# Seven block products for 16 of the down projection's 22 chunks, and a paced queue of weight sums

## The edit

Sixteen of `down`'s 22 K chunks (four groups of four) now go through the seven products, as 28 chunks of 12 matmuls; the other six stay as they were. `down` thus has 34 weight chunks in place of 22. GpSimd's queue makes weight sums for `down` too (16 transfers more), one transfer in flight at a time, each also waiting for TensorE to have reached a given chunk: one every two chunks for `down`'s, from the first `up` chunk, then one every three chunks for `m2`'s. The weights in DRAM are laid out in quarters by the host ahead of the launch.

```diff
-WEIGHTS = [... ("down", 22), ...
+WEIGHTS = [... ("down", 34), ...
...
+GROUPS = {"down": 4, "m2": 8}
+SEVEN = {n: [(kind, g) for g in range(k) for kind in ("r1", "r2", "t11", "r3")]
+         + [(kind, g) for g in range(k) for kind in ("t12", "r4", "t22")] for n, k in GROUPS.items()}
...
         for j in self.feat("up", 2 * NF1):
             self.step("up", j // 2, j % 2)
             self.out(("up", j), "up_y", j + 1)
+            if j % 8 == 7 and j < 8 * GROUPS["down"]:
+                self.combine("down", "r1", j // 8)
+                self.combine("down", "r3", j // 8)
             if j == 17:
                 self.step("first", "down")
         self.pump()
         self.step("rows", "ln3")
-        self.tok_full("down", NF1)
+        self.seven("down")
         self.step("warm", 2)
         self.step("eps")
-        self.boundary_two("down", NF1)
+        self.boundary_two("down", NK["down"])
...
-            def taken():
-                q.wait_ge(S["mm"], CHUNK0["m2"] + 30)
+            def taken(name):
+                q.wait_ge(S["mm"], CHUNK0[name] + 4 * GROUPS[name] - 2)
+                q.wait_ge(S["up_h"], NF1)
                 for t in range(2):
-                    e.copy(vs[:, t, :], bank_of("m2", INTO["r2"][t])[:]).then_inc(S["taken"])
+                    e.copy(vs[:, t, :], bank_of(name, INTO["r2"][t])[:]).then_inc(S["taken"])
...
-                    if n == "m2":
-                        kind, g = TIMES[SEVEN[c][0]], SEVEN[c][1]
-                        if kind in sums:
-                            q.wait_ge(S["sums"], SUMS[kind])
-                        w = (sums[kind] if kind in sums else quarter(kind))[g]
+                    if n in SEVEN and c < len(SEVEN[n]):
+                        kind, g = TIMES[SEVEN[n][c][0]], SEVEN[n][c][1]
+                        if (n, kind) in sums:
+                            q.wait_ge(S["sums"], 16 * (8 * (g // 2) + 5 + "abcd".index(kind) + (16 if n == "m2" else 0)))
+                        w = (sums[n, kind] if (n, kind) in sums else quarter(n, kind))[g]
+                    elif n == "down":
+                        w = d["W_down"][c - len(SEVEN[n]) + 16]
                     else:
                         w = d["W_" + n][c]
...
-            q.wait_ge(S["mm"], CHUNK0["up"] + 1)
-            done = 0
-            for name, w in (("a", "s11"), ("b", "s12"), ("c", "s22"), ("d", "s21")):
-                for part in range(4):
-                    e.dma_start(long_rows(sums[name], part), long_rows(quarter(w), part),
-                                max_dma_last_dim=8192).then_inc(S["sums"], 16)
-                done += 64
-                q.wait_ge(S["sums"], done)
-            for name, w in (("a", "s12"), ("b", "s22"), ("c", "a"), ("d", "c")):
-                for part in range(4):
-                    e.dma_start(long_rows(sums[name], part), long_rows(sums[w] if w in sums else quarter(w), part),
-                                accum_op=ALU.add, max_dma_last_dim=8192).then_inc(S["sums"], 16)
-                done += 64
-                q.wait_ge(S["sums"], done)
+            n = 0
+            for block, pace in (("down", 2), ("m2", 3)):
+                start = 0 if block == "down" else -14
+                for part in range(GROUPS[block] // 2):
+                    for name, w in COPIES:
+                        q.wait_ge(S["mm"], CHUNK0["up"] + start + pace * n + 1)
+                        if n:
+                            q.wait_ge(S["sums"], 16 * n)
+                        e.dma_start(long_rows(sums[block, name], part), long_rows(quarter(block, w), part),
+                                    max_dma_last_dim=8192).then_inc(S["sums"], 16)
+                        n += 1
+                    for name, w in ADDS:
+                        q.wait_ge(S["mm"], CHUNK0["up"] + start + pace * n + 1)
+                        q.wait_ge(S["sums"], 16 * n)
+                        added = sums[block, w] if w in "ac" else quarter(block, w)
+                        e.dma_start(long_rows(sums[block, name], part), long_rows(added, part), accum_op=ALU.add,
+                                    max_dma_last_dim=8192).then_inc(S["sums"], 16)
+                        n += 1
```

More of the change, by code:

```diff
@@ L33 @@
 WEIGHTS = [("tokv", 8), ("in_a", 17), ("kv_k", 8), ("kv_v", 8), ("out1", 8),
-           ("xq", 8), ("xo", 8), ("up", 44), ("down", 22), ("in2_c", 4), ("in2_a", 2), ("in2_v", 2), ("in2_d", 2), ("in2_b", 10),
+           ("xq", 8), ("xo", 8), ("up", 44), ("down", 34), ("in2_c", 4), ("in2_a", 2), ("in2_v", 2), ("in2_d", 2), ("in2_b", 10),
            ("out2", 8), ("m1", 32), ("m2", 56)]
@@ L47 @@
 CHUNK0 = {n: CHUNKS.index((n, 0)) for n, _ in WEIGHTS}
-SEVEN = ([(kind, g) for g in range(8) for kind in ("r1", "r2", "t11", "r3")]
-         + [(kind, g) for g in range(8) for kind in ("t12", "r4", "t22")])
+GROUPS = {"down": 4, "m2": 8}
+SEVEN = {n: [(kind, g) for g in range(k) for kind in ("r1", "r2", "t11", "r3")]
+         + [(kind, g) for g in range(k) for kind in ("t12", "r4", "t22")] for n, k in GROUPS.items()}
 TIMES = {"r1": "a", "r2": "c", "t11": "s11", "r3": "b", "t12": "s21", "t22": "d", "r4": "s22"}
 INTO = {"r1": (5, 7), "r2": (1, 3), "t11": (0, 2), "r3": (4, 6), "t12": (0, 2), "t22": (4, 6), "r4": (1, 3)}
+TAKEN = {"down": 0, "m2": 4}
 QUARTERS = ["s11", "s12", "s21", "s22"]
-SUMS = {"a": 384, "b": 384, "c": 448, "d": 512}
+COPIES = (("a", "s11"), ("b", "s12"), ("c", "s22"), ("d", "s21"))
+ADDS = (("a", "s12"), ("b", "s22"), ("c", "a"), ("d", "c"))
 M2_TILES = [2, 3, 0, 1]
@@ L1045, in mixer_two, with combine, seven @@
         self.boundary("out2", 8, norm)
-    def combine(self, kind, g=0):
+    def combine(self, name, kind, g=0):
         self.combined += 1
[L1049 to L1054, removed]
+        self.combined_at[name, kind, g] = self.combined
+        self.step("combine", name, kind, g)
+    def seven(self, name):
+        n, last = NK[name], 4 * GROUPS[name] - 1
         def x_from(i):
-            kind, g = SEVEN[i]
+            kind, g = SEVEN[name][i] if i < len(SEVEN[name]) else ("", 0)
             if kind in ("r2", "r4"):
-                self.combine(kind, g)
-            self.step("x_from", "m2", i)
-            self.x_split("m2", i)
+                self.combine(name, kind, g)
+            self.step("x_from", name, i)
+            self.x_split(name, i)
         for kind in ("r1", "r2", "t11", "r3"):
             for b in INTO[kind]:
-                self.fill("m2", b)
+                self.fill(name, b)
         for i in range(1, 7):
@@ L1069, in seven @@
             self.need()
-            self.step("seven", i)
+            self.step("seven", name, i)
             self.used += 1
-            if i == 29:
-                self.step("taken")
-            if i == 30:
+            if i == last - 2:
+                self.step("taken", name)
+            if i == last - 1:
                 for kind in ("v", "w"):
                     for t in range(2):
-                        self.combine(kind, t)
-            if i == 31:
-                self.step("seed")
+                        self.combine(name, kind, t)
+            if i == last:
+                self.step("seed", name)
                 for kind in ("c22", "c21"):
                     for t in range(2):
-                        self.combine(kind, t)
+                        self.combine(name, kind, t)
             self.pump()
@@ L1093, in mlp @@
             if k % 4 == 3:
-                self.combine("r1", k // 4)
-                self.combine("r3", k // 4)
+                self.combine("m2", "r1", k // 4)
+                self.combine("m2", "r3", k // 4)
             if k == 8:
@@ L1100, in mlp @@
         self.step("rows", "pl")
-        self.seven()
+        self.seven("m2")
         self.step("warm", 4)
@@ L1137 @@
 FULL = ["out1", "xo", "down", "out2", "m2"]
-NK = {"out1": 8, "xo": 8, "down": NF1, "out2": 8, "m2": len(SEVEN)}
+NK = {"out1": 8, "xo": 8, "down": len(SEVEN["down"]) + NF1 - 16, "out2": 8, "m2": len(SEVEN["m2"])}
 FIRST = {"out1": 1, "xo": 2, "down": 3, "out2": 4, "m2": 5}
@@ L1292, in build_program, with t_of, seven_x @@
         rs = [tiles(more[:, g, :], 2) for g in range(6)] + [tiles(reg(92 + 2 * g, 512), 2) for g in range(2)]
+        hidden = {"down": hid1, "m2": hid2}
         vs, ws = tiles(sq, 2), tiles(sq2, 2)
-        def t_of(which, g):
+        def t_of(name, which, g):
             i, j = int(which[1]) - 1, int(which[2]) - 1
-            return hid2[:, 4 * g + 2 * j:4 * g + 2 * j + 2, 256 * i:256 * i + 256]
-        def seven_x(i):
-            kind, g = SEVEN[i]
+            return hidden[name][:, 4 * g + 2 * j:4 * g + 2 * j + 2, 256 * i:256 * i + 256]
+        def seven_x(name, i):
+            kind, g = SEVEN[name][i]
             if kind == "r3":
-                return t_of("t21", g)
-            return t_of(kind, g) if kind[0] == "t" else rs[g]
+                return t_of(name, "t21", g)
+            return t_of(name, kind, g) if kind[0] == "t" else rs[g]
```

(112 more changed lines are left out.)

## The program it belongs to

```python
D_FF = 256 * ((8 * D_MODEL // 3 + 255) // 256)      # 2816 = 22 chunks of 128
def conv_ffn(x, w_up, conv_w, conv_b, w_down):
    u = causal_dwconv(x @ w_up, conv_w, conv_b)
    g, val = jnp.split(u, 2, axis=-1)
    return (jax.nn.gelu(g) * val) @ w_down          # (512 x 2816) @ (2816 x 1024)
...
x = layer_norm(ALPHA * x + h, ln3_g[l], ln3_b[l])
```

## The kernel as it stood

| quantity | value |
|---|---|
| time, median of 2 | 1262.05 us (1261.78 to 1262.31) |
| profiled execution: time / span | 1262.98 / 1261.1 us |
| PE busy | 1245.6 us, 99%, 6278 matmuls |
| DVE / ACT busy | 816.9 us (65%) / 608.6 us (48%) |
| granted TensorE clock, mean | 0.997 |
| DMA | 186.77 MB, mean 148 GB/s |
| GpSimd's DMA queue | 33.56 MB, 10.3% of 16 engines' span |
| chain that ended last | PE 84%, DVE 3%, ACT 1% |

### Profiler output for the unedited kernel

One profiled execution on the slowest core, in us unless ns is written; L12 is line 12 of the kernel. 1 busy time (PEld: TensorE's weight loads), 2 busy tenths in 40 slices (PEclk: granted clock), 3 DMA queues, 4 the chain that ended last, 5 costly groups with the idle time before them and its releaser, 6 DMA issues.

```text
span 1261.1 us, 15999 instructions
## 1 busy us (share of the span) xinstructions
PE 1245.6 (99%) x6278; PEld 1046.1 (83%) x6278; DVE 816.9 (65%) x1179; ACT 608.6 (48%) x1022; POOL 28.8 (2%) x40
## 2 busy tenths in 40 slices
PE   9999999999999999999999999999999999899997
PEld 9877898898888888888888898778898888788785
DVE  5878877675577555555633488878574443577785
ACT  4666644354446444444422364577443422365563
POOL 0000000000001010110000000000000000000000
PEclk9999999999999999999999999999999999999999
DMA  8455446422238979996433143222243333256562
GB/s 252 150 166 184 134 135 205 128 73 69 90 105 296 338 255 244 238 235 185 159 89 98 51 127 96 84 67 94 90 134 100 101 100 101 100 183 200 166 203 98
DMA packets 53889, 186.77 MB, mean 148 GB/s; under 512 B 5780, under 2 KB 13460, under 8 KB 49464
## 3 DMA queue, kind: packets, MB, share of 16 engines
q1 hardware_dynamic: 48776, 151.82, 37.6%
q0 software_dynamic: 4608, 33.56, 10.3%
q10 hardware_dynamic: 432, 0.39, 0.1%
HBM read 177.88 MB, written 39.32 MB: 172 GB/s over the span
## 4 chain that ended last, share of the span: by engine, by line
PE 84%; DVE 3%; ACT 1%; issue 1%; DVEq 0%; ACTq 0%
PE bank L1391 16%; PE bank L1392 15%; PE bank L1393 15%; PE bank L1592 3%; PE bank L1594 3%; PE bank L1593 3%; PE bank L1532 3%; PE bank L1533 3%; PE bank L1535 3%; PE bank L1536 3%; PE bank L1534 3%; PE bank L1537 3%; PE bank L1642 1%; DVE wlo L2317 1%; PE bank L1513 1%
## 5 line engine op out<-in xcount | busy, mean ns | idle before, releaser
L1391 PE MATMUL bank<-xh,whi 128*128 128x512 f32 (+1 forms) x1136 | 413.8, 364 | 0.8 <-DVE R L2552 0.5
L1392 PE MATMUL bank<-xl,whi 128*128 128x512 f32 (+1 forms) x1136 | 410.0, 361 | 0.0
L1393 PE MATMUL bank<-xh,wlo 128*128 128x512 f32 (+1 forms) x1136 | 409.9, 361 | 0.0
L2317 DVE TENSOR_TENSOR wlo<-stage,whi 128x1024 fp32r<-128x1024 f32 (+1 forms) x246 | 296.6, 1211 | 155.9 <-ACT whi L1825 154.6
L1825 ACT CAST whi<-stage 128x1024 fp32r<-128x1024 f32 (+1 forms) x246 | 253.9, 1038 | 126.0 <-PE bank L1537 58.6
L1391 PEld LDWEIGHTS bank<-xh,whi 128*128 128x128 f32 x1136 | 214.5, 189 | 38.6 <-issue 5.5
L1393 PEld LDWEIGHTS bank<-xh,wlo 128*128 128x128 f32 x1136 | 214.5, 189 | 32.6
L1392 PEld LDWEIGHTS bank<-xl,whi 128*128 128x128 f32 x1136 | 214.6, 189 | 31.9 <-issue 0.2
L1592 PE MATMUL bank<-whi,xh 128*128 128x512 f32 x220 | 86.5, 393 | 5.6 <-issue 3.2
L1594 PE MATMUL bank<-whi,xl 128*128 128x512 f32 x220 | 86.3, 392 | 0.0
L1593 PE MATMUL bank<-wlo,xh 128*128 128x512 f32 x220 | 86.2, 392 | 0.0
(11 more groups left out here) (374 smaller groups left out, 1623.3 us busy)
## 6 DMA issues: line engine op xcount, KB each, us to landing
stage<-in_W_m SPq DMA_DIRECT2D x56, 512.0 KB, 3.6
stage<-in_W_up SPq DMA_DIRECT2D x44, 512.0 KB, 7.7
stage<-in_W_down SPq DMA_DIRECT2D x22, 512.0 KB, 3.7
stage<-in_W_in_a SPq DMA_DIRECT2D x19, 512.0 KB, 4.2
stage<-in_W_out SPq DMA_DIRECT2D x16, 512.0 KB, 3.6
sum_a<-in_W_m POOLq DMA_DIRECT2D x8, 1024.0 KB, 14.6
sum_b<-in_W_m POOLq DMA_DIRECT2D x8, 1024.0 KB, 11.1
stage<-in_W_in_b SPq DMA_DIRECT2D x10, 512.0 KB, 3.6
```

What stands on the lines that cost most here:

```text
L1391: e.matmul(b[:, cols], hi[:, k, :], xh[:, k, cols], start=(k == 0), stop=False)
L1392: e.matmul(b[:, cols], hi[:, k, :], xl[:, k, cols], start=False, stop=False)
L1393: last = e.matmul(b[:, cols], lo[:, k, :], xh[:, k, cols], start=False, stop=(k == 7))
L2317: e.tensor_tensor(wlo[:, plan.place[i], c], stage[:, i % NSTAGE, c], whi[:, plan.place[i], c].bitcast(F32), ALU.subtract).then_inc(S["w_lo"])
```

## On the chip

The edit hardly moved the run time (+0.5%).

The changed kernel takes 1267.33 us (median of 13 runs, 1264.53 to 1276.02) against 1262.2 us (12 runs, 1261.22 to 1264.91): ratio 1.005, 95% interval 1.003 to 1.0069. It is five microseconds slower instead of the five faster that were forecast, and its runs spread over 12 us where those of before spread over 4.

The account below looks back on a forecast made before the run. The prediction took TensorE to bound the kernel: 1262 us, less 10.6 for matmuls saved, plus 2.5 for the switch wait and 3 lost to DMA, gave 1257 us, range 1250 to 1269.

Parts of the forecast that it names:

- The saving, 48 matmuls at 0.22 us, 10.6 us: In down, 336 matmuls replace 384; the 48 that go were all on TensorE's path, worth 10.6 us.
- I take 3 us as lost: In down's seven products, staging and m2's sum transfers overload DMA; six split chunks held ahead hide most, 3 us lost.
- The switch waits about 2.5 us, as in `m2`: Between the two halves of down's seven products, TensorE waits for VectorE's sums, about 2.5 us.
- fed without gaps: In up, down and m2 of the kernel before, TensorE was said to be supplied without gaps; no size given.
- In `up` the queue is eased, but nothing is gained: In up, the transfer queue is eased, but TensorE waited for nothing there, so no time is gained.
- VectorE and ScalarE keep up: In down, both take twelve more splits and the combinations; the same work in m2 fills VectorE to 44.5 of 60 us.
- The strongest way to a slower kernel: Throughout down's seven products staging lands at 10 us or more, a chunk per 4.5 us: about 1288 us; no separate chance.

Follow-up runs that it names:

- the kernel with both edits: Changed kernel with m2's sum transfers begun after down's last chunk and down's first combination and three input splits issued ahead of up's last-chunk work: 1258.07 us, ratio 0.9958.
- the same with the paced queue: Kernel before with only its queue changed: m2's 32 sum transfers one at a time, one every three chunks from the 35th up chunk: 1263.68 us, ratio 1.0009.

## Looking back

### Why the prediction was wrong: the mechanism was named, its size was not, and one wait was left out

What was measured: 1267.33 us against 1262.2, a ratio of 1.005 (1.003 to 1.0069). The forecast was 1257 us, about 5 faster, in a range of 1250 to 1269. The time is in the range, which was wide, but on the other side of the kernel before.

**The main cause** is that transfers for the later MLP's weight sums run beside the seven products of `down`, whose weight chunks last 2.7 us instead of 5.3. With those transfers moved behind `down`, and nothing else altered but their pace, the kernel took 1260.96 us: 6.4 us less, and less than before. TensorE's wait at the switch between the two halves fell from 5.4 to 1.3 us, and the runs agreed within 2 us instead of 12. A second cause is nearly as large in the profiled run: a wait of 4.2 us at the start of `down`. Counted in matmuls missing from full windows of 20 us, the stretch of the switch lost 31 and that of the start 28, together 59 x 0.222 = 13.1 us against 10.7 saved.

**The saving, 48 matmuls at 0.22 us, 10.6 us: right.** The count fell from 6278 to 6230. With `m2`'s sums moved, the first inputs made earlier and the layer norm's loads moved, one profiled run had a span of 1252.0 us, 9.1 us under that of before. The price had to be taken from counts, 90 matmuls in 20 us, and not from the 389 ns that the profile gives as the span of one, which would have promised 19 us. The Trainium skill (Trainium Kernel Development and Optimization, Performance Expectations) says the same, that matmul busy time is a poor measure because matmuls are pipelined; here the trace agrees, with 0.22 us from start to start under spans of 0.39.

**DMA, "I take 3 us as lost": the failing step.** The demand was put at 1.2 of what the DMA engines can carry, staging at 0.60 and sums at up to 0.6 more. That was near enough: the stretch showed a share of 0.87 to 0.97 and chunks that took 7 to 8 us to land, one behind the other. But the deficit was set against 16 us of cushion, six split chunks held ahead. That cushion is shared: the block sums between the two halves need VectorE at a given point of its order, and stand behind the very splits that wait for DMA, so the lateness reached TensorE at the switch after sixteen chunks instead of draining over 28. What it cost was 5.4 us of waiting and a spell with matmuls 0.43 us apart instead of 0.225, for which the sum had no term: 31 matmuls missing in 20 us, 6.9 us, where the undisturbed switch misses 7, 1.5 us. The medians say 6.4 us for the whole, where 3 were forecast.

**"The switch waits about 2.5 us, as in `m2`": misread and incomplete.** The switch of `m2` waits 1.3 us, at 1187 us; the other 1.2 us of the 2.5 stand at 1238 us, near the end of `m2`, where a weight split comes late. The switch of `down` alone cost 1.3 us too, once undisturbed. But `m2` before was not fed without gaps otherwise: its waits had a third row, the longest, put down to "issue", that the prediction left out:

```profile
PE bank L1592 <- issue: 3.2, 1, 3.2
```

It is the start of the seven products: only the first chunk's inputs have buffers of their own, the others share those that `up`'s last chunk still reads. TensorE has the first chunk to work on while VectorE finishes `up`'s last outputs, one weight split, one combination and one input split. A full chunk would cover 5.3 us of that chain, a seven-product chunk 2.7. Putting the combination and the input splits ahead of the work on `up`'s last outputs took the wait away, which shows that it is this chain. In `down` it was a wait of 4.2 us, and with the slow clock behind it 28 matmuls were missing, 13 and 15 in two windows, 6.2 us. The term was readable ahead of time, in the one place where the same code already ran: around `m2`'s start before, from 1080 to 1120 us, 158 matmuls fitted where 180 do, which is 4.9 us.

**"In `up` the queue is eased, but nothing is gained": right.** Staging landed in 3.7 us instead of 7.7, and the kernel before with nothing changed but its sum transfers, issued one at a time and one every three chunks, took 1263.68 us against 1263.17, a ratio of 1.0009 (1.0 to 1.0018).

**VectorE and ScalarE keep up: right on average** (VectorE 67% busy for 65%), and misleading at the two points where the chain runs through them.

**The strongest way to a slower kernel** was the right mechanism at too high a price, 1288 us. The transfers did run almost back to back, since each took 8 to 11 us and the pace of three chunks was 8. But one at a time they slowed staging to a median landing of 6.2 us between 618 and 672 us, 8.2 at most, and not to 10. The price of a chunk, 4.5 us, was high as well: with 10 us to land and 2.3 us for the two steps of the split, a buffer comes round in 12.3 us and three of them give a chunk per 4.1. In the chain of waits through this stretch a buffer came round in 10.6 us, which is a chunk per 3.5 us.

The two causes do not simply add up. Making the first inputs earlier, alone, gave 1270.02 us: its own wait went, and the wait at the switch grew to 10.0 us in the profiled run, the longest of four. With the sums out of the way the same edit brought about 3 us, to 1258.07. With both removed the median stood 5.1 us under that of before (1258.07 against 1263.17), and 5.9 us with the layer norm's loads moved too, so about 5 of the 10.7 us are still missing in the medians, 1.3 of them the switch's own wait. A profiled run with a 3.5 us wait at the switch had a span of 1259.5 us, one with 1.4 us (the loads moved) 1252.0. Why the longer wait comes, and whether it is what the median runs have, stays open: only one run of each kernel has a trace.

The Trainium skill (DMA: Bandwidth & Descriptors, Queues, rings and completion order) says that each DMA engine takes turns between the queues that have work for it, a packet at a time. Two traces fit that, though they show the slowdown and not the turns: with one transfer of GpSimd's queue in flight, staging from 618 to 672 us landed in 6.2 us as the median and 8.2 at most; with none, in 3.6 and 4.3.

### What to carry to other kernels

An algorithm that needs fewer products per byte of weights shortens what each weight chunk covers: divide the DMA bill, and every chain that one chunk hides, by the new chunk length, and keep background transfers out of just that stretch. A cushion of buffers counts only up to the first point where an in-order engine must do something else behind it. When the same scheme already runs elsewhere in the kernel, take all of its waits as the price, those put down to "issue" too; and fix the resource that runs out before the waits ahead of it, since in the other order the fix brought nothing (1270.02 us against 1267.33).

### What the runs showed of the hardware

A single wait of TensorE can cost more than its length. After the 3.5 us wait in the kernel with both edits, the next matmuls started 0.43 us apart instead of 0.225, the lower of the two clocks. From its timeline (start us, us, engine, line):

```profile
662.96 0.77 PE L1606 MATMUL bank<-whi,xh 128*128 128x512 f32 x1 [3.46 <-DVE R L2883]
663.52 0.63 PE L1607 MATMUL bank<-wlo,xh 128*128 128x512 f32 x1
663.95 0.63 PE L1608 MATMUL bank<-whi,xl 128*128 128x512 f32 x1
664.37 0.63 PE L1606 MATMUL bank<-whi,xh 128*128 128x512 f32 x1
664.80 0.63 PE L1607 MATMUL bank<-wlo,xh 128*128 128x512 f32 x1
```

That window of 20 us held 64 matmuls instead of 90: 5.8 us lost for 3.5 us of waiting. After waits of 1.3 and 1.4 us no such spell followed. The wait of 4.2 us at `down`'s start cost 28 matmuls in one profiled run (6.2 us) and 34 in another (7.5 us), so the spell's length differs. It differs even behind the same wait: the one of 3.2 us at `m2`'s start stands in the traces of all seven kernels, and from 1080 to 1120 us between 16 and 28 matmuls were missing of 180, 3.6 to 6.2 us. The kernel before, and the same with the paced queue:

```profile
1080.00:1100.00 20.00, 16.82 (x75) 1.00 0.32 108
1100.00:1120.00 20.00, 20.00 (x83) 0.91 0.55 179
```

```profile
1080.00:1100.00 20.00, 16.82 (x75) 1.00 0.61 169
1100.00:1120.00 20.00, 20.00 (x89) 1.00 0.75 224
```

In the second, matmuls came 0.23 us apart again right behind the wait, with no slow spell; in the other six there was one. What decides it stays open. Two waits of a few microseconds, on a kernel otherwise full, were the price of this change. That they also make its spread is a guess, since its runs above 1272 us had a mean clock of 0.989 to 0.992 and the others mostly 0.992 to 0.994, but no trace of such a run was read.
